# Gate and up projections: VectorE adds the outer corners straight from PSUM, and six instead of five of ten slots use the twofold seven-product scheme

### What does this kernel compute?

```python
D_MODEL, SEQ, DEPTH, D_FF = 1024, 512, 2, 2816

def swiglu_ffn(u, w_gate_up, w_down):
    g, up = jnp.split(u @ w_gate_up, 2, axis=-1)
    return (jax.nn.silu(g) * up) @ w_down

def second_block(x, ...):
    h = x
    for i in range(DEPTH):
        ...
        u = rms_norm_2(h, ffn_pre_g[i])
        y = swiglu_ffn(u, w_gate_up[i], w_down[i])
        h = h + rms_norm_2(y, ffn_post_g[i])
    return h
```

### What was edited?

The number of operations for u3, u4 and c22 stays; they go from GpSimd to VectorE, which reads P7 and P5 in PSUM (P5 twice). The copies of P7 and P5 by ScalarE go. The two-level slots become 2, 3, 5, 6, 8, 9. In VectorE's order s1 of a two-level slot moves into that slot, s4 moves behind u2, s3 behind c11. GpSimd keeps the inner corners and the sums of a22.

```diff
--- before.py
+++ after.py
@@ -3068,7 +3068,7 @@
 
         X11, X12, X21, X22 = [(slice(k, k + 2), slice(f, f + P)) for f in (0, P) for k in (0, 2)]
         SLOTS_UP = range(1, FC // 2)
-        TWO_LEVEL = range(2, FC // 2, 2)
+        TWO_LEVEL = (2, 3, 5, 6, 8, 9)
         PRODUCTS = ("P1", "P6", "P7", "P5", "P2", "P4", "P3")
         LEFT = dict(P1="a11", P6="s2", P7="s3", P5="s1", P2="a12", P4="a22", P3="s4")
         RIGHT = dict(P1="b11", P6="t2", P7="t3", P5="t1", P2="b21", P4="t4", P3="b22")
@@ -3131,12 +3131,13 @@
             behind = [g_n + 1] if g_n + 1 in SLOTS_UP else []
             two_now, two_next = g_n in TWO_LEVEL, g_n + 1 in TWO_LEVEL
             PE_STEPS += [(p, g_n) for p in PRODUCTS if p != "P4"]
-            ACT_STEPS += [("p1", g_n)] + [("high_silu", m) for m in before] + [(c, g_n) for c in ("p7", "p5", "low_silu")]
-            DVE_STEPS += [(c, m) for m in before for c in ("c12", "low", "high")] + [(c, g_n) for c in ("u2", "c11", "c21")]
-            POOL_STEPS += ([("high", m) for m in before if m in TWO_LEVEL] + [(c, g_n) for c in ("u3", "u4", "c22")]
-                           + [("a22", m) for m in behind if two_next] + [("low", g_n)] * two_now)
-            FORM_STEPS += [("s4", g_n)] + [(op, m) for m in behind
-                                           for op in (("a11", "s2", "s3", "s1", "a12") if two_next else ("s3", "s2", "s1"))]
+            ACT_STEPS += [("p1", g_n)] + [("high_silu", m) for m in before] + [("low_silu", g_n)]
+            DVE_STEPS += ([(c, m) for m in before for c in ("c12", "low", "high")]
+                          + [(c, g_n) for c in ("u2", "u3", "u4", "c22", "c11", "c21")])
+            POOL_STEPS += ([("high", m) for m in before if m in TWO_LEVEL] + [("a22", m) for m in behind if two_next]
+                           + [("low", g_n)] * two_now)
+            FORM_STEPS += ([(op, g_n) for op in (("s1", "a12", "s4") if two_now else ("s4",))]
+                           + [(op, m) for m in behind for op in (("a11", "s2", "s3") if two_next else ("s3", "s2", "s1"))])
         LAST_UP = SLOTS_UP[-1]
         ACT_STEPS.append(("high_silu", LAST_UP))
         DVE_STEPS += [(c, LAST_UP) for c in ("c12", "low", "high")]
@@ -3219,10 +3220,10 @@
                                 pe.wait_ge(r, at_least)
                     return
                 n, p = 1 + i // 7, PRODUCTS[i % 7]
-                if p in ("P1", "P7", "P5"):
-                    pe.wait_ge(*copied(l, p.lower(), n))
+                if p == "P1":
+                    pe.wait_ge(*copied(l, "p1", n))
                 else:
-                    pe.wait_ge(*added(l, dict(P6="u2", P2="c11", P4="c21", P3="c12")[p], n))
+                    pe.wait_ge(*added(l, dict(P6="u2", P7="u3", P5="c22", P2="c11", P4="c21", P3="c12")[p], n))
 
             for n in SLOTS_UP:
                 two = n in TWO_LEVEL
@@ -3264,10 +3265,6 @@
                 copy("P1", C11, n)
                 if n > 1:
                     silu(C12, n - 1)
-                copy("P7", C21, n)
-                if n > 1:
-                    act.wait_ge(*added(l, "high", n - 1))
-                copy("P5", C22, n)
                 silu(C11, n)
             silu(C12, LAST_UP)
 
@@ -3333,19 +3330,19 @@
 
         def up_dve(dve, l):
 
-            def add(p, to, n):
+            def add(p, to, other, n):
                 dve.wait_ge(*full(l, p, n))
-                c = corner[:, to, 0:width_of(n)]
-                return V.tensor_tensor(c, product_space(l, p, n), c, ALU.add)
+                V.tensor_tensor(corner[:, to, 0:width_of(n)], product_space(l, p, n), corner[:, other, 0:width_of(n)],
+                                ALU.add).then_inc(hidden_ready, 1)
 
             def last_corner(n):
-                dve.wait_ge(*outer(l, "u4", n))
-                add("P3", C12, n).then_inc(hidden_ready, 1)
+                dve.drain()
+                add("P3", C12, C12, n)
 
             def multiply(half, n):
                 dve.wait_ge(*copied(l, ("low_silu", "high_silu")[half], n))
-                if n not in TWO_LEVEL and half:
-                    dve.wait_ge(*outer(l, "c22", n))
+                if n not in TWO_LEVEL:
+                    dve.drain()
                 V.tensor_tensor(hidden[:, 2 * n:2 * n + 2, (LO, HI)[half]], results(C21 + half, n), results(C11 + half, n),
                                 ALU.mult).then_inc(hidden_ready, 1)
 
@@ -3354,40 +3351,43 @@
                 if n > 1:
                     last_corner(n - 1)
                 form_slot(dve, l, n)[3]()
+                if two_now:
+                    form_left(dve, l, "s1", n)
                 if n > 1:
                     multiply(0, n - 1)
                 if two_now:
-                    form_left(dve, l, "s4", n)
+                    form_left(dve, l, "a12", n)
                 if n > 1:
                     multiply(1, n - 1)
                 if n == 1:
                     form_right(dve, l, "b11")
                     form_right(dve, l, "t2")
-                dve.wait_ge(*full(l, "P6", n))
                 dve.wait_ge(*copied(l, "p1", n))
                 dve.drain()
-                V.tensor_tensor(corner[:, C12, 0:width_of(n)], product_space(l, "P6", n), corner[:, C11, 0:width_of(n)],
-                                ALU.add).then_inc(hidden_ready, 1)
+                add("P6", C12, C11, n)
+                if two_now:
+                    form_left(dve, l, "s4", n)
+                dve.drain()
+                add("P7", C21, C12, n)
                 if n < LAST_UP:
                     third, second, first, fourth = form_slot(dve, l, n + 1)
                     third()
                     second()
+                else:
+                    down_sums(dve, l, 0, slot_w["dve", n][0] + 1)
+                dve.drain()
+                add("P5", C12, C12, n)
+                add("P5", C22, C21, n)
+                if n < LAST_UP:
+                    first()
                     if two_next:
-                        dve.wait_ge(*full(l, "P1", n))
                         form_left(dve, l, "a11", n + 1)
                         form_left(dve, l, "s2", n + 1)
-                        form_left(dve, l, "s3", n + 1)
-                    first()
-                    if two_next:
-                        form_left(dve, l, "s1", n + 1)
-                else:
-                    dve.wait_ge(*full(l, "P7", n))
-                    down_sums(dve, l, 0, slot_w["dve", n][0] + 1)
-                add("P2", C11, n).then_inc(hidden_ready, 1)
-                dve.wait_ge(*outer(l, "c22", n))
-                add("P4", C21, n).then_inc(hidden_ready, 1)
+                add("P2", C11, C11, n)
                 if two_next:
-                    form_left(dve, l, "a12", n + 1)
+                    form_left(dve, l, "s3", n + 1)
+                dve.drain()
+                add("P4", C21, C21, n)
             last_corner(LAST_UP)
 
             def rest():
@@ -3411,7 +3411,7 @@
                 w = slot_w["pool", n][1]
                 x11, x12, x21, x22 = (part(left_block(w, "a22"), b) for b in (X11, X12, X21, X22))
                 s1, s2, s3, s4 = left_sums(l, w, "a22")
-                pool.wait_ge(*formed(l, "s1", n))
+                pool.wait_ge(*formed(l, "a11", n))
                 G.tensor_tensor(out=s1, in0=x21, in1=x22, op=ALU.add)
                 G.tensor_tensor(out=s3, in0=x11, in1=x21, op=ALU.subtract)
                 pool.drain()
@@ -3444,17 +3444,8 @@
             for n in SLOTS_UP:
                 if n - 1 in TWO_LEVEL:
                     corners(1, n - 1)
-                c12, c21, c22 = (corner[:, c, 0:width_of(n)] for c in (C12, C21, C22))
-                pool.wait_ge(*added(l, "u2", n))
-                pool.wait_ge(*copied(l, "p7", n))
-                G.tensor_tensor(out=c21, in0=c21, in1=c12, op=ALU.add).then_inc(outer_added, 1)
                 if n == 1:
                     token_sums("t4")
-                pool.drain()
-                pool.wait_ge(*copied(l, "p5", n))
-                G.tensor_tensor(out=c12, in0=c12, in1=c22, op=ALU.add).then_inc(outer_added, 1)
-                pool.drain()
-                G.tensor_tensor(out=c22, in0=c22, in1=c21, op=ALU.add).then_inc(outer_added, 1)
                 if n + 1 in TWO_LEVEL:
                     weight_sums(n + 1)
                 if n == 1:
@@ -3776,10 +3767,7 @@
                         if slot == 0:
                             for p in PRODUCTS[3:]:
                                 if product_banks(l, p, LAST_UP)[0] in sets[g]:
-                                    if p == "P5":
-                                        eng.wait_ge(*copied(l, "p5", LAST_UP))
-                                    else:
-                                        eng.wait_ge(*added(l, dict(P2="c11", P4="c21", P3="c12")[p], LAST_UP))
+                                    eng.wait_ge(*added(l, dict(P5="c22", P2="c11", P4="c21", P3="c12")[p], LAST_UP))
                         down_group(eng, l, slot, g, w, sets[g])
```

### What did one profiled run look like?

How to read it: one execution, slowest core, us unless ns; L and a number is a source line. 1 busy time by engine, 2 the same in 40 slices (tenths; PEclk the granted TensorE clock), 3 DMA queues, 4 the chain that set the end, 5 groups by cost and what they waited for, 6 DMA issues and landing times.

```text
span 2934.0 us, 34366 instructions
## 1 busy us (share of the span) xinstructions
PE 2802.3 (96%) x13284; PEld 1912.7 (65%) x13284; DVE 1313.1 (45%) x2388; ACT 660.8 (23%) x1412; POOL 734.9 (25%) x945
## 2 busy tenths in 40 slices
PE   8999999899999997999999999999999999999998
PEld 4565543355655432686575789988686574789887
DVE  4543311154433111445432487864447332586854
ACT  3333110133331101106412211101107412211100
POOL 3101111131111111113210256531115410366521
PEclk9999999999999999999999999999999999999999
DMA  3206799821168998420020222222220111122222
GB/s 135 75 29 251 294 426 424 369 111 56 44 243 330 424 425 354 148 86 30 30 86 29 86 87 87 72 79 94 86 87 30 58 58 58 67 79 98 77 72 85
DMA packets 106590, 422.28 MB, mean 144 GB/s; under 512 B 10096, under 2 KB 14320, under 8 KB 91440
## 3 DMA queue, kind: packets, MB, share of 16 engines
q1 hardware_dynamic: 93104, 387.01, 33.8%
q0 software_dynamic: 12736, 30.84, 2.8%
q10 hardware_dynamic: 576, 2.10, 0.2%
HBM read 408.63 MB, written 27.26 MB: 149 GB/s over the span
## 4 chain that ended last, share of the span: by engine, by line
PE 67%; issue 10%; DMA 7%; DVE 5%; POOL 3%; POOLq 3%; DVEq 2%; ACT 2%; SPq 0%; ACTq 0%
PE ps L2545 24%; PE ps L1773 6%; DMA ring_feat<-in_w 6%; PE ps L431 5%; PE ps L2786 4%; PE ps L1112 4%; PE ps L2813 4%; PE ps L1814 3%; PE ps L2687 2%; PE ps L1339 2%; PE ps L2833 2%; PE ps L3476 2%; PE ps L2283 1%; POOL big L3427 1%; PE ps L2070 1%
## 5 line engine op out<-in xcount | busy, mean ns | idle before, releaser
L431 PE MATMUL ps<-ring_feat 128*128 128x512 f32 (+2 forms) x704 | 275.1, 545 | 5.1 <-DMA ring_feat<-in_w_lat 3.0
L2545 PE MATMUL ps<-ring_feat 128*128 128x256 f32 (+1 forms) x1176 | 239.2, 354 | 1.6 <-ACT big L287 1.6
L2545 PEld LDWEIGHTS ps<-ring_feat 128*128 128x128 f32 x1176 | 203.0, 190 | 26.4 <-issue 3.3
L2545 PE MATMUL ps<-big 128*128 128x256 f32 (+1 forms) x1040 | 202.8, 350 | 17.4 <-DVE big L3339 16.1
L431 PEld LDWEIGHTS ps<-ring_feat 128*128 128x128 f32 x704 | 132.7, 191 | 130.9 <-issue 93.7
L2545 PEld LDWEIGHTS ps<-big 128*128 128x128 f32 x1040 | 176.5, 192 | 38.2 <-DVE big L2530 16.8
L2545 PE MATMUL ps<-ring_feat,tmp 128*128 128x256 f32 x544 | 129.1, 384 | 6.8 <-DVE big L3339 6.8
L1828 POOL DMA_INDIRECT expert_out<-tmp,route_i x32 | 32.2, 1005 | 405.0 <-ACT tmp L1823 393.5
L2545 PE MATMUL ps<-tmp 128*128 128x256 f32 x576 | 128.6, 379 | 0.0
L1789 DVE TENSOR_TENSOR tmp<-tmp,ps 128x256 f32<-128x256 f32 x32 | 13.5, 421 | 249.8 <-ACT tmp L1783 249.8
L3427 POOL TENSOR_TENSOR big<-big 128x256 f32<-128x256 f32 x140 | 117.7, 862 | 29.2 <-DVE big L3339 20.4
(11 more groups left out here) (545 smaller groups left out, 5258.9 us busy)
## 6 DMA issues: line engine op xcount, KB each, us to landing
big<-in_w SPq DMA_DIRECT2D x36, 2048.0 KB, 21.1
ring_feat<-in_w SPq DMA_DIRECT2D x36, 2048.0 KB, 28.8
ring_feat<-in_w_gate_up SPq DMA_DIRECT2D x22, 2048.0 KB, 8.0
ring_feat<-in_w_mix_in SPq DMA_DIRECT2D x12, 2048.0 KB, 8.3
e_spare<-in_w SPq DMA_DIRECT2D x12, 1792.0 KB, 24.8
par<-in_w SPq DMA_DIRECT2D x12, 1536.0 KB
ring_feat<-in_w_down SPq DMA_DIRECT2D x12, 1536.0 KB, 6.8
tmp<-in_w_mem_kv SPq DMA_DIRECT2D x6, 2048.0 KB, 25.5
```

The lines of the kernel that those rows point to most:

```text
L431: yield T.matmul(bank, lhs(k), rhs(k), start=k == 0, stop=k == n - 1)
L2545: m = T.matmul(to, lhs[:, j, :], rhs[:, j, :], start=start and j == 0, stop=stop and j == chunks - 1)
```

### How long did it take before?

| what | value |
|---|---|
| median time of three runs | 2940.66 us |
| the profiled execution: its own time / its span | 2935.82 us / 2934.0 us |
| busy over the span: PE, DVE, ACT, POOL | 96%, 45%, 23%, 25% |
| 245 us of the second gate and up stage (2545 to 2790): PE, DVE, ACT, POOL busy | 231.9, 190.8, 32.6, 139.1 us |
| granted TensorE clock there | 0.99 of full speed |
| starts of PE after its stall in slots 4, 6, 8, 10 (second layer) | 2621.00, 2669.96, 2718.25, 2766.61 us |
| stalls of PE at these starts | 3.94, 1.04, 1.99, 2.07 us |
| stall at the start of the down projection (2788.99) | 3.38 us |
| a 128x1024 sum by DVE (`form_slot`): shortest / longest | 1.21 / 3.10 us |

### What was predicted before the run?

VectorE's ordered chain, not TensorE, was taken to pace the stage: 229 us per layer against 216, 13 more, partly absorbed by slack and vanishing contention, so some 20 us more for two layers: 2960 us, range 2932 to 2980.

### Faster or slower?

The kernel now needs 1.5% more time.

The changed kernel takes 2983.04 us (median of four runs), the kernel before 2938.34 us beside it: ratio 1.015, interval 1.0136 to 1.0163. It is 45 us slower, where 20 us slower was forecast; the time lies above the range of 2932 to 2980 us.

The account below looks back on a forecast made before the run.

Parts of the forecast that it names:

- the direction: Whole kernel: slower, some 20 us more for two layers; chance 0.74 of slower by over 0.3%.
- VectorE's ordered chain: Gate and up stage: VectorE's in-order work, including waits for GpSimd's 11.8 us corners and silu, paces it, not nearly full TensorE.
- 216 us for slots 1 to 10: Gate and up stage of the kernel before: time per layer from slot 1 to slot 10, against about 229 us changed.
- way to the other side: Gate and up stage: added adds fit silu waits, stalls vanish; 2911 us at best; faster by over 0.3%: chance 0.14.
- 25.2, 25.4 and 27 us from c21 to c21: VectorE's chain between successive slots' c21: three slots take 77.6 us, where TensorE needs 68 and the old pace gives 72.5.
- slack at the start and vanishing contention: Gate and up stage: PE's early slack and less GpSimd contention absorb some of 13 us per layer, leaving some 20 for two.
- the added adds and the added slot: VectorE per layer: three adds every slot, 0.64 us ordinary or 1.08 two-level each, plus six 1.68 us sums for the added slot.

### Why the forecast had the direction right and the size wrong

**The main cause.** What made the kernel slower is the new set of two-level slots: 2, 3, 5, 6, 8, 9 instead of 2, 4, 6, 8, 10. With that set alone, outer corners left on ScalarE and GpSimd, the kernel took 2992 us where the kernel before took 2936; with the outer corners on VectorE and the old set, 2930 us; with both, 2983 us. So the set costs 53 to 56 us, and the move of the corners gives back 6 to 9. That move always went together with the new order of VectorE's sums; no run separates these two.

**Why the set costs.** A two-level slot saves TensorE 2.3 us (21.9 us of matmuls instead of 24.2) and gives VectorE six more inner sums of 1.7 to 1.85 us (3.5 where GpSimd is in the way), and adds of 1.08 us instead of 0.69. VectorE executes in order, and the multiply of the previous slot's high half stands in its list ahead of this slot's first corner; behind a two-level slot that multiply waits for some 12 us of inner corners on GpSimd and a silu. So one slot hangs on the one before. In the changed kernel the cycle of two-level, two-level, ordinary takes 81.9 us on VectorE and on TensorE alike; its matmuls need 68.0. That both halves of the chain count was seen by cutting each. With the three outer adds narrowed to 128 columns VectorE worked 19.3 us less in the stage, the stage took 16.9 us less (267.0 to 250.1), and the kernel 40 us less. With GpSimd's inner corners cut from seven operations to one, the stage fell from 267.0 to 235.7 us and the kernel's time by 64 us.

**Crowding matters, not only the amount.** With the corners on VectorE, five two-level slots at 2, 3, 5, 6, 8 took 2954 us, the same five apart (2, 4, 6, 8, 10) 2930, with the same operations. By the program's waits VectorE can be neither ahead of the products nor so far behind that their four pairs of banks stay unread, so it cannot save up work in the easy slots; slots 9 and 10, both ordinary, ran at TensorE's own pace and gave nothing back. The other way round, three two-level slots with two ordinary ones between them (2, 5, 8) took 2911 us with more matmuls, 235 us a stage and no stall. With the corners on VectorE, then, three slots beat the old five; no run had four, and whether it holds with the old corners was not run.

**The step that the forecast had right.** That VectorE's ordered chain with GpSimd's corners and the silu in it sets the pace, and not TensorE at 95% busy, held, and so did the direction that followed from it. For the kernel before, it counted 216 us for slots 1 to 10; from c21 of slot 1 to c21 of slot 10 VectorE's timeline shows 218.4. The forecast's way to the other side, adds falling into time in which VectorE waits for silu anyway, did not come: PE stalled more, not less.

**The term that was mis-sized.** The forecast counted 25.2, 25.4 and 27 us from c21 to c21 (ordinary to two-level, two-level to two-level, two-level to ordinary), 77.6 us for three slots. The trace shows 26.8, 26.1 and 29.0, together 81.9. For slots 1 to 10 it counted 229 us, 13 more than before; the trace shows 240.0, 21.6 more than before. Most of the missing 4.3 us a cycle can be found in VectorE's timeline. The inner sums of s2, formed ahead of each two-level slot, so twice a cycle, met GpSimd's sums of a22: that chain, just before the add of c11, took 3.5 us (2672.46 to 2675.98) where 1.68 was counted. Where one chain follows another behind a drain it took 1.85 us, not 1.68 (2676.75 to 2678.60). And then the forecast took something off: it named 13 us more a layer and 20 for two, on the ground that slack at the start and vanishing contention would absorb some. Nothing was absorbed: the stages grew by 21.0 and 20.7 us. That makes 41.7 of the 45 us. The spans of the profiled executions differ by 46.7 us: 6.7 of it lie ahead of the first gate and up stage, where the program is unchanged and the profiled executions of all the runs differ by up to 6.7 us, and behind the second stage 1.7 are given back.

**A point that the forecast did not make.** It counted the added adds and the added slot as one sum, so it could not say that the first half of the change helps and the second hurts. In the old set the added adds are balanced by sums that are no longer slowed. The 30 adds come to 26.6 us a stage (15 of 1.08 us, 15 of 0.69), yet VectorE's busy time in it fell from 191.8 to 185.9 us; in the changed kernel too, the second block sum of each slot, 1.22 us undisturbed, has a median of 1.23 us where it was 2.13 before. TensorE's restarts stayed 48.0 us apart (48.3 before). With the new set and the old corners the same way of counting gave 78.4 us a cycle, and the run showed 83.0. There the excess lies elsewhere: the three steps took 26.9, 27.7 and 28.5 us where 25.5, 23.8 and 29.1 were counted, so above all between two neighbouring two-level slots. What makes it there was not followed further.

**What stays open.** TensorE's granted clock averaged 0.97 in the changed kernel's second stage and 1.00 with three two-level slots, and its busy time there was 241.5 us for some 228 us of matmuls. A part of the matmuls ran at the lower of the two levels, 1.2 GHz, after stalls: from 2700 to 2702 us, behind a stall of 2.26 us, the granted clock was 0.50, and a group of 12 that took 1.60 us in slot 5 took 2.31 behind the stall of 2.48 us in slot 6. This did not make the stage longer as far as the trace tells: in the first layer TensorE was busy for 4.4 us less (237.1 us, granted clock 0.99), and the stage took 267.0 us all the same. That fits VectorE's cycle, which sums to the full 81.9 us with no wait for TensorE in it. Open are, then, the share of the new order of VectorE's sums, and the 3 us of the 45 (5 of 46.7 in the profiled executions) that lie outside the two stages.

### What carries over to other kernels?

When two engines are both busy in a stage, write down the ordered list of the one that is less busy over one full cycle, waits on its neighbours' results included, and compare its sum with the other's work: 212 us of DVE in 267 looked like slack, and with the waits for silu in the list it was the pace. A scheme that saves matmuls and pays in vector work can have a best number and spacing (here 2911 us with three slots of ten, 2930 with five, 2983 with six); count it per slot, not over the kernel, and try fewer as well as more. A change that bundles a helpful move with a harmful one should be counted, and run, in its two halves.

### What did the runs show of the hardware?

A VectorE add with one input in PSUM was not slowed by GpSimd; an operation with both inputs in SBUF was. In the changed kernel the 140 adds of L3335 never took longer than 1.09 us, while the multiplies of L3346 took up to 1.23 us instead of 0.69 and the inner sums of L2525 up to 1.00 instead of 0.43 when GpSimd was at work. The second of the pair of adds at 2731.56 ran from 2732.75 on, beside GpSimd's corners, which began at 2732.74, and took 1.09 us. Instructions of one line each: durations in ns, shortest, median, longest, then first and last start:

```profile
L3335 DVE TENSOR_TENSOR big<-ps,big x140: 676/1080/1092, 1685.8 to 2837.3; 128x896 f32<-128x896 f32 x84, 128x512 f32<-128x512 f32 x56
L3346 DVE TENSOR_TENSOR tmp<-big x40: 691/692/1229, 1710.2 to 2846.5; 128x512 f32<-128x512 f32 x40
...
L2525 DVE TENSOR_TENSOR cst<-big x12: 425/926/997, 2588.7 to 2785.1; 128x256 f32<-128x256 f32 x12
```

The second block sum of each slot shows what taking the outer corners off GpSimd won VectorE. In the kernel before:

```profile
L3296 DVE TENSOR_TENSOR big<-ring_feat,big x20: 1572/2135/2937, 1659.1 to 2753.2; 128x1024 f32<-128x1024 f32 x20
```

In the changed kernel:

```profile
L3293 DVE TENSOR_TENSOR big<-ring_feat,big x20: 1224/1226/1575, 1665.7 to 2807.5; 128x1024 f32<-128x1024 f32 x20
```

The Trainium skill, page "SBUF — State Buffer", section "Who interferes with whom", states that a VectorE instruction with at most one SBUF input does not contend with GpSimd outside the modes that use both ports, and that one with two contends with a GpSimd instruction that reads SBUF. The rows above agree. The same section of the Trainium skill calls the contention an exclusive lock of the shared ports. No run here tried one instruction against one; the rows have VectorE instructions of 0.69 us at up to 1.23 beside GpSimd operations of 0.83 us on average.

Undisturbed, the float32 two-input operations with both inputs in SBUF took 0.42, 0.69 and 1.22 us for 256, 512 and 1024 columns. The Trainium skill, page "VectorE: DVE Perf Modes", section "The TRN2 errata — SBUF-src ops pay a fixed extra latency per instruction", gives (N + 151) / 0.96 ns for a float32 add, which comes to 424, 691 and 1224 ns; the trace agrees. The adds with one input in PSUM took 1.09 us for 896 columns, where the same formula comes to 1091 ns. A narrow operation thus keeps a large fixed part, and four of 256 columns cost 1.68 to 1.85 us with their drains, more than one of 1024 (1.22 us).
